# Later squares and outputs on VectorE, and spaced loads of keys and queries

### Which function is being tuned?

```python
def diff_attention(q1, q2, k1, k2, v, lam):        # q*, k*: (B, H, S, 64), v: (B, H, S, 128)
    ...
        a1 = masked_softmax(jnp.einsum('bhqd,bhkd->bhqk', qb1, k1).astype(jnp.float32) * scale, mask)
        a2 = masked_softmax(jnp.einsum('bhqd,bhkd->bhqk', qb2, k2).astype(jnp.float32) * scale, mask)
        w = (a1 - lam * a2).astype(v.dtype)
        return jnp.einsum('bhqk,bhkd->bhqd', w, v)
...
od = diff_attention(dq[0], dq[1], dk[0], dk[1], dv, lam)
od = rmsnorm(od, diff_subln[i]) * (1.0 - lam_init)
out_a = jnp.einsum('bsc,cd->bsd', od.reshape(B, S, DIFF_HEADS * DIFF_V_DIM), w_o_diff[i])
```

### What was edited?

Three things are moved; no arithmetic is added or taken away. VectorE makes all four squares of a group in one go, behind the copy of the next small block (in the last group but one of a head behind a large one), where it made two before that copy and two after it. It writes the group's output behind the second small block after the group (there behind the large block, before the next group's factors) and not behind the first large one. SyncE's transposes follow in the same way, and the four transfers of keys and queries of heads 2 to 7 get places of their own in its queue, seven steps apart. GpSimd's list of roots is moved by one block for one group in four.

```diff
--- before.py
+++ after.py
@@ -446,15 +446,15 @@
 
             at_ = {}
             for g in range(32):
-                k = ENDS[4 * g + 4][3] + LAG_D if g < 31 else len(STD)
+                k = ENDS[4 * g + 4 + (g % 4 == 2)][3] + LAG_D if g < 31 else len(STD)
                 at_.setdefault(min(k, len(STD)), []).append(g)
             return at_
 
         def order_turns():
 
-            at_ = [(ENDS[4 * g + 5][3] + LAG_D if g < 31 else len(STD) + 8, "turn", g) for g in range(32)]
-            at_ += [(34 * (h - 1), "kq", h) for h in range(2, 8)]
-            return [x[1:] for x in sorted(at_)]
+            at_ = [(ENDS[4 * g + 6 + (g % 4 == 2)][3] + LAG_D if g < 31 else len(STD) + 8, "turn", g) for g in range(32)]
+            at_ += [(34 * (h - 1) + 7 * i, "kq", (h, i)) for h in range(2, 8) for i in range(4)]
+            return [x[1:] for x in sorted(at_, key=lambda x: x[0])]
 
         TBS = [(0, 3, 1, 2)] + [(0, 1, 2, 3)] * 7
         ORDM = order_m()
@@ -1287,14 +1287,15 @@
                                   in_=bk(b).rearrange("p (h d) -> p h d", h=4)).then_inc(back[b], 1)
                 for n in range(128):
                     block(n)
+                    if n % 16 == 15:
+                        block_out(n // 4 - 1)
                     if n % 4 == 3:
                         factors(n // 4)
-                        squares(n // 4, 0, 2)
-                    elif n >= 4 and n % 4 == 0:
-                        squares(n // 4 - 1, 2, 4)
-                    elif n >= 4 and n % 4 == 1:
+                    elif n >= 4 and (n % 4 == 0 and n % 16 != 12 or n % 16 == 13):
+                        squares(n // 4 - 1, 0, 4)
+                    elif n >= 4 and n % 4 == 2 and n % 16 != 14:
                         block_out(n // 4 - 1)
-                squares(31, 2, 4)
+                squares(31, 0, 4)
                 block_out(31)
 
             def dve_c(s):
@@ -1667,13 +1668,12 @@
             def to_scratch(s, n, qk, c, src, done):
                 e.dma_start(out=scr_d[s, qk, c].rearrange("m i t -> (m i) t"), in_=src[:]).then_inc(done, 16)
 
-            def load_kq(s, h):
-                filled(kq_last(s, h))
-                g = h % 2
-                for qk, dst in ((1, (KD[g], KD[g])), (0, QD[g])):
-                    for m in range(2):
-                        e.dma_start(out=dst[m][64 * m:64 * m + 64, :],
-                                    in_=scr_d[s, qk, :, 2 * h + m]).then_inc(d_kq[g], 16)
+            def load_kq(s, h, i):
+                if i == 0:
+                    filled(kq_last(s, h))
+                g, m = h % 2, i % 2
+                qk, dst = ((1, (KD[g], KD[g])), (0, QD[g]))[i // 2]
+                e.dma_start(out=dst[m][64 * m:64 * m + 64, :], in_=scr_d[s, qk, :, 2 * h + m]).then_inc(d_kq[g], 16)
 
             def load_latent_consts():
                 e.dma_start(out=lgb[:, 0:384], in_=qn_d.partition_broadcast(128)).then_inc(d_lgb, 16)
@@ -1744,13 +1744,15 @@
                         e.wait_ge(d_rs, 64 * (s + 1))
                         for n in range(2):
                             e.wait_ge(d_stg[n], 96 * (s + 1))
-                        load_kq(s, 0)
-                load_kq(s, 1)
+                        for n in range(4):
+                            load_kq(s, 0, n)
+                for n in range(4):
+                    load_kq(s, 1, n)
                 for what, n in TURNS:
                     if what == "turn":
                         turn_d(s, n)
                     else:
-                        load_kq(s, n)
+                        load_kq(s, *n)
                 filled(("c", s, 0, 0, 0))
                 turned_d(e, s, 31)
                 e.dma_start(out=gbcE[:], in_=g_ffn_d.partition_broadcast(128)).then_inc(d_gbc, 16)
```

### What did one profiled run look like?

How to read it: one execution, slowest core, us unless ns; L and a number is a source line. 1 busy time by engine, 2 the same in 40 slices (tenths; PEclk the granted TensorE clock), 3 DMA queues, 4 the chain that set the end, 5 groups by cost and what they waited for, 6 DMA issues and landing times.

```text
span 2921.8 us, 65781 instructions; the slowest of 8 cores (2899.4 to 2921.8 us)
## 1 busy us (share of the span) xinstructions
PE 2755.0 (94%) x23920; PEld 1643.7 (56%) x23920; DVE 1345.3 (46%) x3282; ACT 1248.4 (43%) x1705; POOL 592.3 (20%) x1074
## 2 busy tenths in 40 slices
PE   5899998999999999999978999999999999999998
PEld 3445567874444458448443555777744444674573
DVE  4755446774335221222776553566633442112237
ACT  4255588992223110220452655899922231102114
POOL 4510012222102110111356000222211021001113
PEclk9999999999999999999989999999999999999999
DMA  8334542215435674676563425322154466756762
GB/s 186 80 78 79 82 56 46 48 34 66 39 59 129 87 96 64 87 105 91 161 153 88 94 63 79 57 46 47 34 63 39 87 121 82 92 68 91 107 86 116
DMA packets 350700, 239.79 MB, mean 82 GB/s; under 512 B 153650, under 2 KB 323762, under 8 KB 350388
## 3 DMA queue, kind: packets, MB, share of 16 engines
q0 software_dynamic: 230240, 113.00, 31.1%
q1 hardware_dynamic: 120148, 122.58, 16.5%
HBM read 290.84 MB, written 33.55 MB: 111 GB/s over the span
## 4 chain that ended last, share of the span: by engine, by line
PE 77%; DVE 9%; issue 4%; DMA 4%; POOL 3%; ACT 2%; DVEq 0%; SPq 0%; POOLq 0%; ACTq 0%
PE ps L514 59%; PE ps L749 4%; PE ps L671 4%; PE ps L719 3%; PE ps L693 2%; DVE odf L1256 2%; ACT pt L979 1%; DVE odf L1263 1%; DVE odf L1244 1%; POOL fstat L1450 1%; PE ps L579 1%; DVE odn L1277 1%; PE ps L558 1%; DMA wslot<-w_ukv_v 1%; PE ps L647 1%
## 5 line engine op out<-in xcount | busy, mean ns | idle before, releaser
L514 PE MATMUL ps<-h2T,wslot 128*128 128x512 bf16 x2816 | 610.1, 379 | 0.1
L986 ACT ACTIVATE pt<-ps 128x1024 bf16<-128x1024 f32 x544 | 509.9, 1058 | 39.3 <-PE ps L719 35.2
L514 PEld LDWEIGHTS ps<-h2T,wslot 128*128 128x128 bf16 x2816 | 274.6, 98 | 329.6 <-issue 0.2
L514 PE MATMUL ps<-hT,wslot 128*128 128x512 bf16 x1792 | 414.2, 380 | 0.0
L1026 ACT ACTIVATE sg<-ps 128x512 f32<-128x512 f32 x176 | 105.1, 597 | 634.9 <-PE ps L514 634.9
L749 PE MATMUL ps<-V,pt 128*128 128x129 bf16 x4352 | 325.4, 222 | 31.2 <-DVE odf L1244 20.9
L979 ACT ACTIVATE pt<-ps 128x1024 bf16<-128x1024 f32 (+1 forms) x320 | 271.2, 894 | 183.3 <-PE ps L671 145.5
L1340 DVE TENSOR_TENSOR hid<-ps,sg 128x512 bf16<-128x512 f32 x176 | 121.6, 691 | 416.9 <-PE ps L514 416.9
L514 PE MATMUL ps<-wslot,hid 128*128 128x256 bf16 x2816 | 308.1, 273 | 0.0
L749 PEld LDWEIGHTS ps<-V,pt 128*128 128x128 bf16 x4352 | 255.3, 98 | 71.0 <-issue 42.9
L514 PEld LDWEIGHTS ps<-wslot,hid 128*128 128x128 bf16 x2816 | 275.1, 98 | 33.1
(11 more groups left out here) (154 smaller groups left out, 3391.4 us busy)
## 6 DMA issues: line engine op xcount, KB each, us to landing
wslot<-w_ffn_gate POOLq DMA_DIRECT2D x44, 512.0 KB, 5.8
wslot<-w_ffn_up POOLq DMA_DIRECT2D x44, 512.0 KB, 7.7
wslot<-w_ffn_down POOLq DMA_DIRECT2D x16, 1408.0 KB, 12.2
xsA<-x SPq DMA_DIRECT2D x32, 512.0 KB, 10.6
xsD<-x SPq DMA_DIRECT2D x32, 512.0 KB, 4.1
y<-ys SPq DMA_DIRECT2D x32, 512.0 KB, 2.7
scr<-stg SPq DMA_DIRECT2D x24, 512.0 KB, 3.0
rtab<-rope_tabs SPq DMA_DIRECT2D x32, 256.0 KB, 4.1
```

The costliest lines, as they stand in the source:

```text
L514: ins = e.matmul(out, lhsT=lh, rhs=rh, start=i == 0, stop=i == n - 1)
L986: e.activation(out=p[:], in_=pair(r), func=AF.Exp, scale=SC_D).then_inc(back[r], 1)
```

### How long did it take before?

| what | value |
|---|---|
| time, median of 3 runs | 2934.62 us (2924.24 to 3237.76) |
| time of the profiled execution | 2923.32 us |
| its span on the slowest core | 2921.8 us |
| TensorE busy | 2755.0 us (94%) |
| VectorE busy | 1345.3 us (46%) |
| ScalarE busy | 1248.4 us (43%) |
| GpSimd busy | 592.3 us (20%) |
| in 500 to 620 us (differential attention, first sequence): TensorE busy | 52.69 + 58.28 us |
| in the same stretch: VectorE busy | 39.12 + 42.87 us |
| in the same stretch: ScalarE busy | 51.57 + 58.57 us |

### What happened to the run time?

Change in run time: -1.2%.

| what | before | after |
|---|---|---|
| time, median of 6 runs each | 2931.35 us (2921.23 to 3255.02) | 2893.49 us (2880.97 to 3168.17) |
| profiled execution | 2923.32 us | 2884.55 us |
| its spans, mean of the 8 cores | 2908.6 us | 2874.2 us |
| TensorE's waits for the accumulator copies, mean of the cores | 20.4 us | 4.7 us |
| TensorE's waits without a releaser in differential attention, mean | 18.0 us | 1.9 us |

The ratio after to before is 0.9877, 95% interval 0.9853 to 0.9901. The last two rows add up TensorE's waits in the value matmuls (L749), the score matmuls (L719) and the value projection between them (L647).

A forecast was written before the change was run, and what follows sets the result against it. It took TensorE's waits in differential attention, for VectorE's accumulator copies and for late instructions, as the recoverable loss, ceiling 37.7 us. Terms of 14 + 11 = 25 us off about 2931 gave 2906 us, range 2885 to 2936.

The forecast's parts named there:

- both forecast mechanisms: Differential attention: later output hides GpSimd's root, 14 us of copy waits; spaced transfers prevent late instructions, 11 us of stops.
- VectorE is the only engine close to TensorE: Differential attention: only VectorE's load was said to come near TensorE's, though it idles 87.9 us behind GpSimd's root.
- Ceiling of 37.7 us, no TensorE work removed: Differential attention: most the change could save, 20.9 us of accumulator-copy waits plus 16.8 us of stops, 1.3%.
- The output one block further back hides GpSimd's root; 14 us: Differential attention: taking VectorE's output a block later returns 14 us of TensorE's 20.9 us waits for accumulator copies.
- four squares in a row: VectorE in differential attention: two more squares than before, 0.35 us each, delay a large block's copy less than the root's wait.
- TensorE's stops without a semaphore are instructions that arrive late behind the four transfers: Attention matmuls: about 8 us after a head's transfers TensorE stops, 3.28 us once; such stops total 16.8 us.
- Four short transfers may still cause a short stop each; 11 us: Heads 2 to 7: spacing transfers returns 11 us of 16.8 us of stops, allowing for short stops that remain.
- Heads 0 and 1 keep their bursts: Differential attention: only heads 2 to 7 get spaced transfers, so heads 0 and 1 were left out; no separate size.
- Strongest way to slower: the last quarter of a head's keys and queries lands late at its start: SyncE's queue: 5 us late at each of 12 heads gives about 2965 us; slower by over 2% had 3%.

### Why was the prediction right, and where its sizes were off?

It said 2906 us, 25 us less than before; measured are 2893.49 us and a ratio of 0.9877 [0.9853, 0.9901], which is 29 to 43 us of about 2925. The time lies in its range (2885 to 2936 us) and went the forecast way, through both forecast mechanisms, but the gain is about 10 us larger. It lies there by little: three of the six runs took less than 2885 us.

**The main cause of the gain is that TensorE no longer waits in differential attention, for two reasons of nearly the same size.** Its waits for accumulator copies fell from 20.4 to 4.7 us (mean of the cores) and its stops without a releaser from 18.0 to 1.9 us, together 31.8 us, beside 34.4 us by which the mean span fell. The stops also cost clock: behind 25 of them on the eight cores before, and behind one after, TensorE ran at 1.2 GHz for 3.4 us, an estimated 5 us per core that the waits do not show. With the spaced transfers alone the kernel took 0.9925 of the time before, with VectorE's order alone 0.9925 as well.

- *"VectorE is the only engine close to TensorE."* Wrong, though nothing in the sum hung on it. In 500 to 620 us of the kernel before ScalarE was busy for 110.1 us, TensorE for 111.0 us and VectorE for 82.0 us; after, ScalarE has 118.8 us, TensorE 117.6 us and VectorE 88.0 us. VectorE mattered by when it worked and not by how much, and ScalarE has hardly any slack left in this stretch.
- *"Ceiling of 37.7 us, no TensorE work removed."* The work is the same, but the ceiling was a little low. It counted waits of two lines on one core and nothing for the clock; the span of the slowest core fell by 38.8 us (from 2921.8 to 2883.0 us), with TensorE busy there for 2755.0 and 2747.3 us.
- *"The output one block further back hides GpSimd's root; 14 us."* Right, measured 15.7 us. VectorE's idle time behind the root fell from 87.9 to 10.2 us. With the output moved and the squares left two and two, the waits for copies were 9.2 us, so the output's place is 11 us of it and the squares' place the rest. The prediction said only that four squares in a row would delay a copy by less than the root had done; they help, probably because none of them now stands ahead of the small block's copy.
- *"TensorE's stops without a semaphore are instructions that arrive late behind the four transfers."* Right as to the transfers: with the burst put 14 steps later the stops came back (19.9 us) and ended 9.5 to 14.2 us behind it, where before they had ended 9.2 to 12.7 us behind it. That it is instructions shows in where the stops stand: in the seven kernels that were run all 166 stops over 0.7 us, on the cores with a whole record, fall on the same three neighbouring places of every 256 TensorE instructions, and 51,684 instructions in 202 blocks of 16 KB are 256 to a block. In the queues, blocks come every 4 to 8 us in the attention stage after, and around one burst before none came for ten. The Trainium skill ("Runtime: NRT & Kernel Launch", section "Instruction fetch mechanics") says that an engine's instruction memory is refilled in 16 KiB blocks by a DMA queue of its own while the engine runs on, and that the cost is "mostly hidden". The trace agrees on the block (202, of 3.31 MB in all), and for most of them the cost is hidden here too: before, 63 stops over 0.7 us stood on the eight cores, some eight of 202 blocks per core. Those were not hidden, at 18.0 us per core. The Trainium skill ("DMA: Bandwidth & Descriptors", "Queues, rings and completion order") says that each DMA engine takes turns between its queues packet by packet; no run here shows by which route a block is kept for several microseconds.
- *"Four short transfers may still cause a short stop each; 11 us."* This is the step that missed: the term was mis-sized. The stops gave back 16.1 us, and up to 5 us more through the clock behind them, which the prediction did not count; 1.9 us of stops are left in all. The prediction took the 16.8 us of two lines on one core (the third line, the value projection, has 2.0 us more there, and the mean of the cores is 18.0 us) and a third off for short stops that did not come.
- *Heads 0 and 1 keep their bursts.* They cost little, for a reason the prediction did not see. Before the change the burst for head 1 in the second sequence on core 0, issued at 1818.3 us, has no transpose behind it for 16.4 us, and no stop over 0.6 us follows it. With the bursts moved by 14 steps and the transposes behind them held back by 6.0 to 12.0 us, the stops were 6.3 us, against 19.9 us with transposes right behind the bursts. A stop mostly needs both. A burst alone can be enough, though: 8 of those 48 bursts still had a stop. The longest stop left after the change, 2.17 us on core 0, began 14.6 us behind the burst for head 1; no transpose stood between them, but GpSimd's queue was moving data as well (31% of the DMA engines' time from 1820 to 1835 us), so it does not show what a burst does alone.
- *Strongest way to slower: the last quarter of a head's keys and queries lands late at its start.* It did not happen; no wait for that transfer shows among TensorE's waits after. Its limit was also added up wrongly: 6 us at each of 12 heads on 2906 us are 2978 us, still within 2% of 2931 us (2990 us); it would have taken 7 us.

What stays open is how a burst and its transposes hold a block up, and when exactly TensorE may go on. In 26 of the 63 stops before, a block lands 1.3 to 1.7 us before TensorE goes on; in the other 37 the last block had landed 2.3 to 5.3 us before, and the profile does not show what ended them. Open is also why VectorE's order alone took the stops from 18.0 to 12.2 us. The transposes come 2.9 to 4.6 us behind the burst there and 1.8 to 3.5 us before, which fits, but where the requests for blocks fall among the bursts may also matter, and that was not varied. The 4.5 us of the squares' place were not resolved in the time.

### What carries over to other kernels?

A gap of an engine in the middle of a group of like instructions, with no semaphore to explain it, is worth a look at what the DMA queues carry in the ten microseconds before, and at whether such gaps stand whole multiples of 256 instructions apart, as all of them did here. Spreading four transfers of 256 KB that stood in a row, with nothing but their places changed, was worth 0.75% here, and holding the next transfers back from such a burst took the stops from 19.9 to 6.3 us. A value that another engine makes in about 2 us should be asked for a block or two later than it is begun, even where the engine that asks is idle a third of the time, as VectorE was here; the wait delays the work behind it, not only its own. Two such losses are not simply added: alone the parts took 20.6 and 19.3 us off the mean span, and the whole change took off 34.4 us, on another chip.

### What did the runs show that was not expected?

- A stop does not begin with its burst: the 63 stops over 0.7 us before began 6 to 13 us after the burst's first transfer was issued and ended 8 to 15 us after it. Which line shows the stop (score matmuls, value matmuls or value projection) says nothing about its cause; it is the line that stands at that place of the 256 instructions.
- Behind 25 of these stops TensorE's granted clock was 0.50 for 3.4 us. A stop of 3.28 us, for example, was followed by such a stretch with 42 matmuls, where the next one as long had 71.
- Transposes issued behind a burst also landed late: a median of 4.4 us in the window around a burst before, and 2.4 us in a window with one single transfer after. Around a moved burst (571 to 580 us) it was 7.0 us.
- The stops differ between cores that run the same program, 13.6 to 22.8 us before, where the waits for copies are 19.8 to 20.9 us on all eight.
